# Layer 1's first norms, gates' projection and w_in rows put within the down products, chunk 0's seven projections in a row, and two VectorE steps of the mixer swapped

## The chip, the cores and the metric

One Trainium2 chip, all eight NeuronCores. Each core computes one of the eight sequences and runs the same program; there is no traffic between cores. The metric is device time of the slowest core in microseconds. The work of a core is spread over TensorE (PE, matmuls), VectorE (DVE), ScalarE (ACT), GpSimd (POOL) and SyncE (SP); the last two, and ScalarE at a few places, also issue the DMA transfers.

## The reference

A trunk of two layers over x (8 x 2048 x 1024). Cut to what matters:

```python
for l in range(DEPTH):                          # DEPTH = 2
    mod = silu(c) @ ada_w[l] + ada_b[l]         # shift1, scale1, gate1, shift2, scale2, gate2
    h = rms_norm(x, norm1_g) * (1 + scale1) + shift1
    proj = h @ w_in                             # 1024 -> 2576 columns
    u_pool, r_q, r_k, r_v, r_g, g_q, g_k, g_v, g_a, g_g = split(proj)
    # A: causal pooling; B: retention, rotary q/k, chunks of 128; C: gated linear
    # attention, decay = log_sigmoid(g_a @ gla_wa2 + gla_ba) / 16, chunks of 64
    x = x + gate1 * (concat(A, B * silu(r_g), C * silu(g_g)) @ w_out)
    h = rms_norm(x, norm2_g) * (1 + scale2) + shift2
    u = causal_depthwise_conv(h @ w_up)         # width 3, 5632 columns
    a, g = split(u)
    x = x + gate2 * ((silu(g) * a) @ w_down)
return rms_norm(x, final_g)
```

## The kernel before

x lives transposed in SBUF for the whole program (features on partitions, 8 blocks of 256 tokens, called duos). Every engine has its program written out by hand, in order, and engines meet at counting semaphores (`p_...` raised by TensorE, `a_...` by ScalarE, `v_...` by VectorE, `g_...` by GpSimd, `d_...` by DMAs). Nothing is scheduled by a tool: the order of the calls is the order on each engine.

**Mixer.** One function per engine (`pe_iter`, `act_iter`, `dve_iter`, `pool_iter`) is called for t = -4 (or -2) to 17. In iteration t the engines do the attention of chunk t (128 tokens), the projections of chunk c = t+1, and the output projection of earlier chunks. On TensorE an iteration begins with the scores (L770), then come the decay logits of chunk c (L778), half an output projection (L744), the state product (L807), the outputs (L818, L819), two projections (L735), the cumulative sums of the log decays (L751, L754), three projections, the other half of L744, the pooling (L871), the transposes of q and k (L722), the swish gates' projections, the gates' low-rank input (`pe_ga`, L716, for two chunks at once), the transposes of y (L895) and the pooling's product (L899). The softplus of the logits is made by ScalarE (L1110 to L1113) and split in three bf16 parts by GpSimd (L549 to L553) before L751 can run; ScalarE's exponentials of the sums (L1123 to L1125) follow. VectorE: masked scores (L1398), residual (L1390), on every second iteration the norm products h = xn * a + b (L1406, eight of them), state (L1417), rotary (L1421 to L1425), row sums of squares (L1428), y1 = outputs times reciprocal root (L1431), gated q and k (L1435), y = y1 times swish gate (L1438), copies of transposed q and k (L1444, L1446). GpSimd makes the norm's sums of squares (L590 to L594) and xn (L557 or L583).

**FFN.** Two halves of 1024 tokens (r = 0, 1 in layer 0). In each, 22 up products (L945) with convolution on ScalarE and VectorE and the gate product on GpSimd (L614), then eight down products (L965, two passes of 22 matmuls each, evacuated by L1510). GpSimd issues every w_up, w_down and w_in transfer, all with a cast from float32 to bf16. Three w_down buffers rotate, so w_down m+3 is issued when product m has been computed.

**Layer 1's modulation** is computed beside layer 0's FFN from rows of ada_t that SyncE loads into three rotating buffers (L414): GpSimd multiplies row block i by c (`pool_am`, L600), ScalarE sums it (`act_am`, L1245) and frees the buffer. 24 blocks belong to each half: 19 within the up products, five in the down products.

**The boundary.** Within layer 0's last down products GpSimd also issues the eight w_in transfers of layer 1, and sums of squares and xn of duo 0 are made; the norm products of duo 0 follow product 6. Everything else of layer 1 waits for the last down product: `pe_mixer` for l = 1 calls `pe_iter` from t = -2. In layer 0 the corresponding start is `pe_begin`.

```python
for i in range(43, 48):          # ScalarE and GpSimd, r == 1: after the up products
for k in ((0, 1), (2,), (3,), (4,), (5,), (6,), (7,))[m]:   # GpSimd: w_in rows, after w_down m+3
```

Of the kernel before, what the change touches and what calls it, by code (L numbers as in the profile page):

```python
# [139 lines left out]
def build(nc):  # L140
# [91 lines left out]
    gaT = CB.alloc(256 * 2, BF16)  # L232
    wa2b = CB.alloc(192 * 2, BF16)
# [40 lines left out]
    G = MB.alloc(2 * 4 * 4, F32, "p (s q) -> p s q", s=2)  # L274
# [226 lines left out]
    def pool_mixer(e, l):  # L501
        if l == 0:
            e.wait_ge(p_mod.sem, 16)
        else:
            e.wait_ge(p_dn.sem, 32); e.wait_ge(v_dn.sem, 32)
        for i in range(QN[l], min(QN[l] + 3, QN[l + 1])):
            pool_mod(e, i)
# [8 lines left out]
        for t in range(-2, 18):  # L516
# [20 lines left out]

    def pool_iter(e, l, t):
        g = 16 * l + t
        n = g + 1  # L540
        par = (t + 1) % 2
# [5 lines left out]
        if in_c(t):  # L547
            e.wait_ge(a_sph.sem, n + 1); e.wait_ge(a_spb.sem, n + 1)
            g_sp.up(e.tensor_tensor(spb, spb, sp3[:, 0, :, 0:48], ALU.subtract))  # L549
            e.wait_ge(g_sp.sem, 3 * n + 1)  # L550
            g_sp.up(e.tensor_copy(sp3[:, 1, :, 0:48], spb))
            e.wait_ge(g_sp.sem, 3 * n + 2)
            g_sp.up(e.tensor_tensor(sp3[:, 2, :, 0:48], spb, sp3[:, 1, :, 0:48], ALU.subtract))  # L553
        if st_duo(t - 1) is not None and t < 0:
            du = 8 * l + st_duo(t - 1)
            e.wait_ge(a_rstd.sem, du + 1); e.wait_ge(g_sqs.sem, du + 1)
            g_n1.up(e.tensor_tensor(xn, X[:, du % 8], rstd.unsqueeze(1).broadcast_to([128, KC, 256]), ALU.mult))  # L557
# [15 lines left out]
        if in_c(t):  # L573
# [28 lines left out]
    def pool_ffn(e, l):  # L602
        e.wait_ge(p_wo.sem, 32 * (l + 1)); e.wait_ge(v_x.sem, 64 * (l + 1)); e.wait_ge(a_pm.sem, 16 * (l + 1)); e.wait_ge(g_rbf.sem, 16 * (l + 1))
        for hf in range(2):
# [4 lines left out]
            for j in range(NJ):  # L609
# [5 lines left out]
                if l == 0 and j < 19:  # L615
                    pool_am(e, 24 * hf + j)
# [10 lines left out]
            for m in range(8):  # L627
# [6 lines left out]
                if r == 0 and m == 5:  # L634
                    e.wait_ge(v_n2.sem, 6)
                    for i in range(19, 24):
# [35 lines left out]
    def pe_mixer(e, l):  # L672
# [9 lines left out]
        else:  # L682
            e.wait_ge(v_dn.sem, 32)
        for t in range(0 if l == 0 else -2, 18):
            pe_iter(e, l, t)

    def pe_begin(e):
# [68 lines left out]

    def pe_iter(e, l, t):
# [4 lines left out]
        if in_t(t):  # L762
            e.wait_ge(v_tr.sem, g + 1)
            e.wait_ge(v_y1.sem, g)
            if g == 0:
                e.wait_ge(a_sgr.sem, 1); e.wait_ge(a_sgg.sem, 1)
# [6 lines left out]
        if in_c(t):  # L773
            if t == -1:
                e.wait_ge(d_small.sem, 144 * (l + 1)); e.wait_ge(v_zero.sem, 1)
            e.wait_ge(a_ga.sem, 8 * l + c // 2 + 1)
            e.wait_ge(v_tr.sem, nn(n))
            p_gl.up(e.matmul(ps[6][:, 0:192], gaT[:, 128 * (c % 2):128 * (c % 2) + 128], wa2b, start=True, stop=True))  # L778
# [16 lines left out]
        if len(mods(l, t)):  # L795
            e.wait_ge(v_mod.sem, 2)
# [25 lines left out]
        if st_duo(t - 1) is not None:  # L822
            e.wait_ge(g_sqs.sem, 8 * l + st_duo(t - 1) + 1)
            for b in range(2):
                ins = e.matmul(S01[:, b, :], onesb, sqs[:, 128 * b:128 * b + 128], start=True, stop=True)
            p_st.up(ins)

        if in_c(t):
            if t == -1:
                e.wait_ge(d_win.sem, 128); e.wait_ge(d_cbt.sem, 16)  # L830
# [5 lines left out]
            if g > 0:  # L836
# [112 lines left out]
    def pe_down(e, l, hf):  # L949
        r = 2 * l + hf  # L950
        for m in range(8):
# [9 lines left out]
            else:  # L961
                for tb in range(2):
# [3 lines left out]
                    p_dn.up(ins)  # L966
            if hf == 0 and m < 4:
# [131 lines left out]

    def act_iter(e, l, t):  # L1100
# [436 lines left out]
```

## Time and profile before

| | |
|---|---|
| three runs | 1597.32, 1598.4, 1650.32 us; median 1598.4 |
| profiled execution | 1598.23 us; spans 1583.8 to 1597.0 us, slowest core 4 |
| TensorE busy | 1470.5 us, 92% |
| VectorE, ScalarE, GpSimd busy | 991.5, 822.8, 811.7 us |
| up products L945 | 598.8 us, 2728 matmuls of 380 ns |
| projections L735 | 297.6 us, 1736 matmuls |
| down products L965 | 201.6 us, 904 matmuls |

Busy times of TensorE overlap at their ends (a matmul's duration holds its pipeline, so 380 ns stands for one started about every 216 ns). In a timeline a row is one instruction or a run of equal ones: start and length in us, engine, line of the kernel, operation, output and input; in square brackets how long the engine had stood still before it and what ended that. `issue` means that nothing in the profile explains the wait.

### The profile page before, as it was taken

To read this page: it belongs to the slowest core of one execution; us is meant where nothing else is said; L and a number is where in the kernel's file an instruction comes from. 1 tells how busy PE (TensorE), PEld (TensorE's weight loads), DVE (VectorE), ACT (ScalarE), POOL (GpSimd) and SP (SyncE) were. 2 spreads that over 40 slices of the span, in tenths; PEclk is the share of its full clock that TensorE was granted. 3 is DMA by queue.
4 is the path that set the end of the run, shared out by engine and by line. 5 is a ranking of instruction groups with operands and counts; after the bars stand their busy time and mean duration, and the time that the engine had idled before them with its cause. 6 is when DMAs were issued, how large, how long until landed. Compare 5 with 4: busy or idle time off the path is not lost.

```text
span 1597.0 us, 29592 instructions; the slowest of 8 cores (1583.8 to 1597.0 us)
## 1 busy us (share of the span) xinstructions
PE 1470.5 (92%) x10154; PEld 849.7 (53%) x10239; DVE 991.5 (62%) x1368; ACT 822.8 (52%) x1419; POOL 811.7 (51%) x714
## 2 busy tenths in 40 slices
PE   0479999989999999999897999998999999999998
PEld 0357777764444444444345677776444444444457
DVE  6556776777777327776125677677777632777545
ACT  3365566655666317776116566664554420666432
POOL 3456665565776446776544555556334450334301
PEclk9989999999999999999999999999999999999999
DMA  9973441028767448774781000002644542644362
GB/s 278 187 177 68 77 78 15 2 45 166 155 150 153 81 107 151 150 154 94 134 159 44 2 2 1 2 2 41 103 76 73 79 88 44 109 76 74 48 170 107
DMA packets 40273, 148.60 MB, mean 93 GB/s; under 512 B 5568, under 2 KB 5824, under 8 KB 38208
## 3 DMA queue, kind: packets, MB, share of 16 engines
q0 software_dynamic: 26304, 90.31, 35.2%
q1 hardware_dynamic: 13392, 54.03, 10.5%
q10 hardware_dynamic: 432, 2.36, 0.4%
q8 instruction: 87, 1.43, 0.4%
q14 instruction: 58, 0.48, 0.1%
HBM read 228.58 MB, written 8.39 MB: 148 GB/s over the span
## 4 chain that ended last, share of the span: by engine, by line
PE 73%; DMA 8%; DVE 8%; issue 4%; ACT 4%; POOL 2%; DVEq 0%; ACTq 0%; SPq 0%; POOLq 0%
PE ps L945 35%; PE ps L735 12%; PE ps L965 11%; PE ps L744 5%; PE ps L1024 3%; DMA arena<-w_up 2%; DMA arena<-w_in 2%; DMA arena<-ada_w 2%; DVE arena L1406 1%; PE ps L722 1%; DMA arena<-w_down 1%; DVE arena L1428 1%; PE ps L730 1%; DVE arena L1424 1%; DMA arena<-ada_t 1%
## 5 line engine op out<-in xcount | busy, mean ns | idle before, releaser
L945 PE MATMUL ps<-arena 128*128 128x512 bf16 x2728 | 598.8, 380 | 7.0 <-DMA arena<-w_up 2.7
L945 PEld LDWEIGHTS ps<-arena 128*128 128x128 bf16 x2784 | 272.0, 98 | 333.0 <-issue 5.4
L614 POOL TENSOR_TENSOR arena<-arena 128x1024 bf16<-128x1024 f32 x88 | 207.2, 2354 | 275.2 <-ACT arena L1249 275.2
L1490 DVE SCALAR_TENSOR_TENSOR arena<-ps,arena 128x1023 f32<-128x1023 f32 x176 | 225.7, 1283 | 149.7 <-ACT arena L1241 149.6
L735 PE MATMUL ps<-arena 128*128 128x384 bf16 (+1 forms) x1736 | 297.6, 325 | 1.4 <-ACT arena L1125 1.1
L1491 DVE SCALAR_TENSOR_TENSOR arena<-ps,arena 128x1022 f32<-128x1022 f32 x176 | 225.5, 1281 | 18.4
L735 PEld LDWEIGHTS ps<-arena 128*128 128x128 bf16 x1736 | 166.2, 99 | 89.8 <-issue 8.0
L1241 ACT ACTIVATE arena<-ps,arena 128x1022 f32<-128x1022 f32 (+1 forms) x176 | 212.1, 1205 | 0.2 <-issue 0.2
L965 PE MATMUL ps<-arena 128*128 128x512 bf16 x904 | 201.6, 381 | 6.5 <-DMA arena<-w_down 4.9
L1510 DVE SCALAR_TENSOR_TENSOR arena<-ps,arena 128x512 f32<-128x512 f32 (+2 forms) x80 | 50.7, 642 | 219.2 <-PE ps L965 157.0
L965 PEld LDWEIGHTS ps<-arena 128*128 128x128 bf16 x924 | 90.5, 98 | 114.2 <-issue 8.3
L744 PE MATMUL ps<-arena 128*128 128x256 bf16 x1024 | 123.7, 276 | 9.7 <-ACT arena L1180 6.5
L1240 ACT ACTIVATE arena<-ps,arena 128x1 f32<-128x1 f32 x176 | 52.3, 347 | 145.6 <-PE ps L945 145.6
L600 POOL TENSOR_TENSOR arena<-arena 128x1024 f32<-128x1024 f32 x48 | 112.9, 2360 | 12.9 <-DMA arena<-ada_t 10.3
L744 PEld LDWEIGHTS ps<-arena 128*128 128x128 bf16 x1024 | 100.3, 99 | 26.0 <-issue 10.7
L1249 ACT ACTIVATE arena<-arena 128x1024 f32<-128x1024 f32 x88 | 93.0, 1056 | 13.9 <-DVE arena L1491 13.9
L530 POOL TENSOR_TENSOR arena<-arena 128x2048 f32<-128x2048 f32 x16 | 73.7, 4605 | 24.0 <-DVE arena L1381 15.0
L577 POOL COPY arena<-arena 128x192 bf16<-128x192 bf16 x64 | 34.1, 560 | 99.9 <-DVE arena L1435 99.9
L1237 ACT COPY arena<-ps 128x2 f32<-128x2 f32 x88 | 14.2, 162 | 133.9 <-PE ps L945 133.9
L1390 DVE SCALAR_TENSOR_TENSOR arena<-ps,arena 128x256 f32<-128x256 f32 x128 | 55.4, 476 | 34.8 <-PE ps L744 34.8
L1245 ACT ACTIVATE arena<-arena 128x1024 f32<-128x1024 f32 x48 | 50.7, 1057 | 45.3 <-POOL arena L600 45.3
L1024 PE MATMUL ps<-arena 128*128 128x128 bf16 (+2 forms) x657 | 70.3, 268 | 2.8 <-DMA arena<-w_down 2.5
(189 smaller groups left out, 1895.7 us busy)
## 6 DMA issues: line engine op xcount, KB each, us to landing
arena<-w_up POOLq DMA_DIRECT2D x88, 512.0 KB, 6.5
arena<-ada_t SPq DMA_DIRECT2D x48, 512.0 KB, 4.1
arena<-w_down POOLq DMA_DIRECT2D x32, 704.0 KB, 9.4
arena<-w_in POOLq DMA_DIRECT2D x16, 644.0 KB, 19.2
arena<-ada_w SPq DMA_DIRECT2D x16, 512.0 KB, 15.6
arena<-ada_w POOLq DMA_DIRECT2D x32, 256.0 KB, 6.7
outT<-arena SPq DMA_DIRECT2D x7, 1024.0 KB, 3.9
arena<-xT SPq DMA_DIRECT2D x6, 1024.0 KB, 7.1
```

The source lines that it names most:

```text
L530: g_n2.up(e.tensor_tensor(dst, X[:, du], rstd.unsqueeze(1).broadcast_to([128, KC, 256]), ALU.mult))
L600: g_am.up(e.tensor_tensor(adar[i % 3], adar[i % 3], crow, ALU.mult))
L614: g_act.up(e.tensor_tensor(actb[:, j, :], Y[:, j % 2, 0, :], Y[:, j % 2, 1, :], ALU.mult))
L735: ins = e.matmul(ps[bank][:, 0:c1 - c0], hT[:, c // 2 % 2, k, 128 * (c % 2):128 * (c % 2) + 128], Win[:, k, c0:c1], start=(k == 0), stop=( ...
L744: ins = e.matmul(ps[4 + b][:, 256 * i:256 * i + 256], Wout[:, k, (m0 + i) * 128:(m0 + i + 1) * 128], yT[:, (t - 2) // 2 % 2, k, :], start= ...
L945: ins = e.matmul(pair(u)[:, 512 * tb:512 * tb + 512], wu[:, J % 3, k, 128 * q:128 * q + 128], src[:, k, :], start=(k == 0), stop=(k == KC ...
L965: ins = e.matmul(ps[6 + tb], w[:, j, :], actb[:, j, 512 * tb:512 * tb + 512], start=(j == 0), stop=(j == NJ - 1))
L1024: ins = e.matmul(b[:, 0:w_], w[:, j, :], actb[:, j, c0:c0 + w_], start=(j == 0), stop=(j == NJ - 1))
L1241: a_y.up(e.activation(Y[:, j % 2, q, 2 * hf:1024], pair(u)[:, 2 * hf:1024], AF.Identity, bias=col(("cb", l), ch, 1), scale=c2))
L1249: a_silu.up(e.activation(Y[:, J % 2, 1, :], Y[:, J % 2, 1, :], AF.Silu))
L1490: chain(e, e.scalar_tensor_tensor(Yb[:, 1:1024], P[:, 0:1023], col(("cw", l), 44 + ch, 1), Yb[:, 1:1024], ALU.mult, ALU.add))
L1491: v_conv.up(e.scalar_tensor_tensor(Yb[:, 2:1024], P[:, 0:1022], col(("cw", l), ch, 1), Yb[:, 2:1024], ALU.mult, ALU.add))
```

## The change

It has six parts.

1. In `dve_iter` the gated q and k stand ahead of y1.
2. In both layers chunk 1's logits, softplus, split and cumulative sums are made before the scores of chunk 0 (`pe_second`, `act_gate` and `pool_gate` called for n + 1 at t = -1), into other PSUM places; chunk 1's first three projections too, in layer 1 as they were in layer 0.
3. The norm products of duo 1 (`dve_h`) move from iteration 0 to iteration -1 (layer 0) and into the down products (layer 1).
4. Three more ada_t blocks of each half are taken within the up products (22 rather than 19).
5. Within layer 0's last down products: w_in rows two by two at product 1 and so the last after product 5's other work; duo 0's sums, xn and norm products earlier, duo 1's added; the gates' low-rank projection of duo 0 between the two passes of product 7.
6. Layer 1 starts with `pe_begin_again`: chunk 0's seven projections in a row, with logits and sums among them, in other PSUM banks.

```diff
     def pool_mixer(e, l):
...
         else:
             e.wait_ge(p_dn.sem, 32); e.wait_ge(v_dn.sem, 32)
+            for t in range(-2, 0):
+                pool_iter(e, l, t)
...
     def pool_iter(e, l, t):
-        if in_c(t):
...
+        if in_c(t) and c != 1:
+            pool_gate(e, n)
...
             g_kp.up(ins)
+            if c == 0:
+                pool_gate(e, n + 1)
...
-                if l == 0 and j < 19:
+                if l == 0:
                     pool_am(e, 24 * hf + j)
...
                 if r == 1 and m < 7:
-                    for k in ((0, 1), (2,), (3,), (4,), (5,), (6,), (7,))[m]:
+                    for k in ((0, 1), (2, 3), (4,), (5,), (6,), (7,), ())[m]:
                         pool_win(e, 1, k)
-                if r == 1 and m == 0:
-                    for i in range(43, 48):
+                if r == 1 and m == 1:
+                    for i in range(46, 48):
                         pool_am(e, i)
-                if r == 1 and m in (3, 4):
-                    pool_iter(e, 1, m - 7)
-            if r == 1:
-                pool_sqs(e, 9)
+                if r == 1 and m in (2, 3):
+                    pool_iter(e, 1, m - 6)
+                if r == 1 and m == 4:
+                    pool_sqs(e, 9)
+                if r == 1 and m == 5:
+                    pool_n1(e, 9)
...
+    def pe_begin_again(e):
+
+        e.wait_ge(d_small.sem, 288); e.wait_ge(a_ga.sem, 9); e.wait_ge(v_conv.sem, 88)
+        p_gl.up(e.matmul(ps[0][:, 0:192], gaT[:, 0:128], wa2b, start=True, stop=True))
+        pe_proj(e, 0, 256, 640, 5, p_qkr)
+        pe_proj(e, 0, 1792, 2176, 3)
+        pe_proj(e, 0, 1408, 1792, 4, p_qkg)
+        e.wait_ge(v_dn.sem, 32)
+        p_gl.up(e.matmul(ps[7][:, 0:192], gaT[:, 128:256], wa2b, start=True, stop=True))
+        pe_cs(e, 16, ps[1], 0)
+        pe_proj(e, 0, 640, 1024, 2, p_v)
+        pe_proj(e, 0, 0, 256, 6, p_u)
+        e.wait_ge(a_e1.sem, 17)
+        pe_proj(e, 0, 1024, 1408, 0, p_gr)
+        e.wait_ge(a_eb.sem, 17)
+        pe_proj(e, 0, 2192, 2576, 1, p_gg)
+
+    def pe_second(e, l):
+        e.wait_ge(v_rb.sem, 16 * l + 1)
+        pe_proj(e, 1, 256, 640, 5, p_qkr)
...
+        pe_tr(e, 16 * l)
+        e.wait_ge(a_v.sem, 16 * l + 1)
+        pe_proj(e, 1, 640, 1024, 2)
+        pe_proj(e, 1, 1792, 2176, 3, p_v)
+        e.wait_ge(v_tr.sem, 16 * l + 1)
+        pe_cs(e, 16 * l + 1, ps[6], 192)
...
+                    if r == 1 and m == 6 and tb == 0:
+                        e.wait_ge(a_ln.sem, 9)
+                        pe_st(e, 9)
+                    if r == 1 and m == 7 and tb == 0:
+                        e.wait_ge(d_win.sem, 128); e.wait_ge(v_h.sem, 9)
+                        pe_ga(e, 0, ps[5])
...
-            if r == 1 and m in (3, 4):
+            if r == 1 and m == 3:
                 e.wait_ge(v_conv.sem, 88)
-                pe_iter(e, 1, m - 7)
+                pe_st(e, 8)
...
     def act_iter(e, l, t):
...
+        if c == 0:
+            act_gate(e, n + 1, ps[7][:, 0:192])
...
-                if l == 0 and 1 < j < 21:
+                if l == 0 and j > 1:
                     act_am(e, 24 * hf + j - 2)
...
     def dve_iter(e, l, t):
...
+        if in_c(t):
+            e.wait_ge(p_qkg.sem, n + 1); e.wait_ge(a_eb.sem, n + 1)
+            v_qkg.up(e.tensor_tensor(qkt[:, 8:16, 0:48], ...
         if in_t(t):
             e.wait_ge(a_rs.sem, g + 1)
             v_y1.up(e.tensor_tensor(...
-        if in_c(t):
-            e.wait_ge(p_qkg.sem, n + 1); e.wait_ge(a_eb.sem, n + 1)
-            v_qkg.up(e.tensor_tensor(qkt[:, 8:16, 0:48], ...
...
+        if t == -1 and l == 0:
+            dve_h(e, l, 1)
...
-                if r == 1 and m == 6:
+                if r == 1 and m == 3:
                     e.wait_ge(a_am.sem, 48)
                     mod_finish(e, 1, 0, 48, modsum)
                     mod_derive(e, 1, 0)
-                    dve_iter(e, 1, -4)
-                    dve_iter(e, 1, -3)
+                if r == 1 and m in (4, 6):
+                    dve_h(e, 1, m // 2 - 2)
```

What that does to the order on the engines, at three places. On VectorE, in each mixer iteration with both an attention chunk and a projected chunk (rotary, row sums, y1 from ps01, gated q and k from ps45, y), before and then changed:

```order
L1425 TENSOR_TENSOR arena<-arena 128x8x24
L1428 TENSOR_REDUCE arena<-arena 128x8
L1431 TENSOR_TENSOR arena<-ps01,arena 128x768
L1435 TENSOR_TENSOR arena<-ps45,arena 128x8x48
L1438 TENSOR_TENSOR arena<-arena 128x768
```

```order
L1466 TENSOR_TENSOR arena<-arena 128x8x24
L1469 TENSOR_REDUCE arena<-arena 128x8
L1472 TENSOR_TENSOR arena<-ps45,arena 128x8x48
L1475 TENSOR_TENSOR arena<-ps01,arena 128x768
L1479 TENSOR_TENSOR arena<-arena 128x768
```

The gated q and k now stand between the row sums and y1.

On TensorE, from layer 0's last down pass to layer 1's first transposes (L965 and L997 the down passes, L716 and L749 the gates' low-rank input, L735 and L768 projections, L751/L754 and L784/L787 the cumulative sums, L722 and L755 the transposes), before and then changed:

```order
L965 MATMUL ps7<-arena 128x512 x22
L716 MATMUL ps45<-arena 32x256 x8
L778 MATMUL ps6<-arena 128x192
L825 MATMUL ps01<-arena 128x128 x2
L735 MATMUL ps45<-arena 128x384 x8
L735 MATMUL ps23<-arena 128x384 x8
L751 MATMUL ps6<-arena 128x192 x3
L754 MATMUL ps6<-arena 128x1 x6
L735 MATMUL ps23<-arena 128x384 x8
L735 MATMUL ps6<-arena 128x256 x8
L735 MATMUL ps45<-arena 128x384 x8
L722 MATMUL ps6<-arena 128x128 x8
```

```order
L749 MATMUL ps45<-arena 32x256 x8
L997 MATMUL ps7<-arena 128x512 x22
L719 MATMUL ps01<-arena 128x192
L768 MATMUL ps45<-arena 128x384 x8
L768 MATMUL ps23<-arena 128x384 x8
L768 MATMUL ps45<-arena 128x384 x8
L724 MATMUL ps7<-arena 128x192
L784 MATMUL ps01<-arena 128x192 x3
L787 MATMUL ps01<-arena 128x1 x6
L768 MATMUL ps23<-arena 128x384 x8
L768 MATMUL ps6<-arena 128x256 x8
L768 MATMUL ps01<-arena 128x384 x16
```

The low-rank input is ahead of the last down pass, three projections stand between the logits and the sums, and the swish gates' projections come before any transpose.

On GpSimd, from the small transfers at the end of the up products through the down products of layer 0's second half (L600 and L607 the ada_t products, L590 to L594 and L597 to L601 sums of squares, L557 and L542 xn), before and then changed:

```order
L499 DMA arena<-w_down 128x2816
L468 DMA arena<-w_in 128x2576 x2
L600 TENSOR_TENSOR arena<-arena 128x1024 x5
L499 DMA arena<-w_down 128x2816
L468 DMA arena<-w_in 128x2576
L499 DMA arena<-w_down 128x2816
L468 DMA arena<-w_in 128x2576
L499 DMA arena<-w_down 128x2816
L468 DMA arena<-w_in 128x2576
L590 TENSOR_TENSOR arena<-arena 128x1024
```

```order
L499 DMA arena<-w_down 128x2816
L468 DMA arena<-w_in 128x2576 x2
L499 DMA arena<-w_down 128x2816
L468 DMA arena<-w_in 128x2576 x2
L607 TENSOR_TENSOR arena<-arena 128x1024 x2
L499 DMA arena<-w_down 128x2816
L468 DMA arena<-w_in 128x2576
L597 TENSOR_TENSOR arena<-arena 128x1024
L599 TENSOR_TENSOR arena<-arena 128x512
L601 TENSOR_TENSOR arena<-arena 128x256
```

The second w_down of this stretch is no longer behind ada_t products, and two of these are left of five.

## Rows read from the trace of the kernel before

**Rows 1.** The page's first line.

```profile
span 1597.0 us, 29592 instructions; the slowest of 8 cores (1583.8 to 1597.0 us)
```

**Rows 2.** The page's part 4, the chain that ended last, by engine.

```profile
PE 73%; DMA 8%; DVE 8%; issue 4%; ACT 4%; POOL 2%; DVEq 0%; ACTq 0%; SPq 0%; POOLq 0%
```

**Rows 3.** Waits of TensorE, layer 0's mixer, 105 to 345: total, times, longest.

```profile
PE ps L722 <- DVE arena L1435: 3.5, 5, 1.2
```

**Rows 4.** Waits of TensorE, layer 1's mixer, 880 to 1100.

```profile
PE ps L722 <- DVE arena L1435: 5.2, 7, 1.0
```

**Rows 5.** Timelines of VectorE and TensorE, layer 1, iterations 3 and 4.

```profile
911.80 0.96 DVE L1431 TENSOR_TENSOR arena<-ps,arena 128x768 f32<-128x768 f32 x1 [0.91 <-ACT arena L1136]
...
915.12 0.84 DVE L1446 COPY arena<-ps 64x512 bf16<-64x512 bf16 x2
...
917.13 0.60 PE L770 MATMUL ps<-arena 128*128 128x256 bf16 x4
...
923.41 3.63 PE L735 MATMUL ps<-arena 128*128 128x384 bf16 x24
...
926.37 0.94 DVE L1428 TENSOR_REDUCE arena<-arena 128x8 f32<-128x768 f32 x1
928.22 0.96 DVE L1431 TENSOR_TENSOR arena<-ps,arena 128x768 f32<-128x768 f32 x1 [0.91 <-ACT arena L1136]
929.09 0.55 DVE L1435 TENSOR_TENSOR arena<-ps,arena 128x384 bf16<-128x384 f32 x1
...
929.78 0.61 PE L722 MATMUL ps<-arena 128*128 128x128 bf16 x8 [0.68 <-DVE arena L1435]
```

**Rows 6.** Timeline of TensorE, 785 to 878: last down products, layer 1's first iterations.

```profile
790.40 11.13 PE L965 MATMUL ps<-arena 128*128 128x512 bf16 x44 [4.89 <-DMA arena<-w_down]
...
801.48 28.65 PE L965 MATMUL ps<-arena 128*128 128x512 bf16 x129
...
845.97 0.60 PE L770 MATMUL ps<-arena 128*128 128x256 bf16 x4
...
848.83 2.76 PE L735 MATMUL ps<-arena 128*128 128x384 bf16 x16
...
853.51 0.41 PE L751 MATMUL ps<-arena 128*128 128x192 bf16 x3 [1.92 <-POOL arena L553]
...
853.91 5.31 PE L735 MATMUL ps<-arena 128*128 128x384 bf16 x24
...
864.03 0.60 PE L770 MATMUL ps<-arena 128*128 128x256 bf16 x4
...
877.37 0.61 PE L722 MATMUL ps<-arena 128*128 128x128 bf16 x8 [1.34 <-DVE arena L1435]
```

**Rows 7.** Timeline of GpSimd's queue in the same down products.

```profile
759.47 0.60 POOL L499 DMA_DIRECT2D arena<-w_down  x1
...
776.62 2.35 POOL L600 TENSOR_TENSOR arena<-arena 128x1024 f32<-128x1024 f32 x1 [8.51 <-DMA arena<-ada_t]
...
781.74 0.59 POOL L499 DMA_DIRECT2D arena<-w_down  x1
```

**Rows 8.** DMA issues between 781 and 782: count, KB, us from issue to landing.

```profile
arena<-w_down POOLq DMA_DIRECT2D x1, 704.0 KB, 8.4
```

**Rows 9.** Busy time by stretch: PE, PEld, DVE, ACT, POOL, PEclk, DMA share, GB/s.

```profile
785.00:790.00 5.00, 0.46 (x2) 0.01 (x1) 0.75 (x1) 0.09 (x1) 3.43 (x4) 1.00 1.03 159
...
810.00:815.00 5.00, 4.95 (x24) 2.24 (x23) 0.75 (x1) 0.00 (x0) 0.00 (x0) 1.00 1.04 174
```

**Rows 10.** Timeline of TensorE, layer 0, iterations 0 and 1.

```profile
91.00 0.41 PE L751 MATMUL ps<-arena 128*128 128x192 bf16 x3 [0.98 <-POOL arena L553]
...
92.59 3.42 PE L735 MATMUL ps<-arena 128*128 128x256 bf16 x16 [1.05 <-ACT arena L1125]
...
98.20 0.61 PE L722 MATMUL ps<-arena 128*128 128x128 bf16 x8 [1.76 <-DVE arena L1435]
...
116.38 0.61 PE L722 MATMUL ps<-arena 128*128 128x128 bf16 x8 [0.57 <-DVE arena L1435]
```

More of the change, by code:

```diff
@@ L503, in pool_mixer @@
             e.wait_ge(p_mod.sem, 16)
+            for i in range(3):
+                pool_mod(e, i)
         else:
             e.wait_ge(p_dn.sem, 32); e.wait_ge(v_dn.sem, 32)
-        for i in range(QN[l], min(QN[l] + 3, QN[l + 1])):
-            pool_mod(e, i)
+            for t in range(-2, 0):
+                pool_iter(e, l, t)
         for k in (2, 3, 4):
@@ L515, in pool_mixer @@
             e.wait_ge(d_tab.sem, 32); e.wait_ge(a_trig.sem, 2)
-        for t in range(-2, 18):
+        for t in range(-2 if l == 0 else 0, 18):
             pool_iter(e, l, t)
@@ L546, in pool_iter @@
                                    fac.unsqueeze(1).unsqueeze(3).broadcast_to([128, 2, 8, 24]), ALU.mult))
-        if in_c(t):
[L548 to L557, printed above, removed]
+        if in_c(t) and c != 1:
+            pool_gate(e, n)
+        if st_duo(t - 1) is not None and t < 0 and not (l == 1 and t == -1):
+            pool_n1(e, 8 * l + st_duo(t - 1))
         if 13 <= t < 16:
@@ L682, in pe_mixer @@
         else:
-            e.wait_ge(v_dn.sem, 32)
-        for t in range(0 if l == 0 else -2, 18):
+            pe_begin_again(e)
+        pe_second(e, l)
+        for t in range(18):
             pe_iter(e, l, t)
@@ L755, in pe_cs, with pe_st @@
         p_cs.up(ins)
+    def pe_st(e, du):
+        e.wait_ge(g_sqs.sem, du + 1)
+        for b in range(2):
+            ins = e.matmul(S01[:, b, :], onesb, sqs[:, 128 * b:128 * b + 128], start=True, stop=True)
+        p_st.up(ins)
     def pe_iter(e, l, t):
@@ L764, in pe_iter @@
             e.wait_ge(v_y1.sem, g)
[L765 to L766 removed]
+            if t == 0:
+                e.wait_ge(a_sgr.sem, 16 * l + 1); e.wait_ge(a_sgg.sem, 16 * l + 1)
             if st_duo(t - 2) is not None:
@@ L822, in pe_iter @@
         if st_duo(t - 1) is not None:
[L823 to L826, printed above, removed]
+            pe_st(e, 8 * l + st_duo(t - 1))
         if in_c(t):
-            if t == -1:
-                e.wait_ge(d_win.sem, 128); e.wait_ge(d_cbt.sem, 16)
             e.wait_ge(v_h.sem, 8 * l + c // 2 + 1)
@@ L1117, in act_iter @@
             act_n2sq(e, l, 3)
-        if st_duo(t - 1) is not None and n != 0:
+        if st_duo(t - 1) is not None and c != 0:
             act_rstd(e, 8 * l + st_duo(t - 1))
@@ L1216, in act_ffn @@
                 if l == 0:
-                    for i in range(19, 24):
+                    for i in range(20, 24):
                         act_am(e, i)
             elif l == 0:
-                for i in range(43, 48):
+                for i in range(44, 48):
                     act_am(e, i)
@@ L1400, in dve_iter @@
             dve_wo(e, l, t, 0)
-        if t == -3 or (t >= 0 and ga_duo(t) is not None):
-            du = 0 if t == -3 else ga_duo(t)
-            e.wait_ge(g_n1.sem, 8 * l + du + 1); e.wait_ge(p_gg.sem, nn(16 * l + 2 * du - 2)); e.wait_ge(p_ga.sem, nn(8 * l + du - 1))
-            for k in range(KC):
-                ins = e.tensor_scalar(hT[:, du % 2, k, :], xn[:, k, :], a12[:, l, 0, k:k + 1], modT[:, l, k:k + 1], ALU.mult, ALU.add)
-            v_h.up(ins)
+        if t == -3 or (t > 0 and ga_duo(t) is not None):
+            dve_h(e, l, 0 if t == -3 else ga_duo(t))
         if in_t(t):
```

85 lines of the change are left out of this document (47 added, 38 removed).

## The prediction

> **What bounds the kernel now.** I read the page first: the slowest core spans 1597.0 us, the fastest 1583.8 [rows 1], and the chain that ended last is 73% TensorE, 8% DMA, 8% VectorE [rows 2]. So a microsecond is won only where TensorE stands still, and I looked for its waits stage by stage. In the up and down products of the FFN it has next to none; the change leaves that arithmetic alone. The waits are in three places. (a) In the mixers' steady part, the list of waits has one entry that recurs: the transposes of q and k (L722) for VectorE's gated q,k (L1435), 3.5 us in layer 0 [rows 3] and 5.2 us in layer 1 [rows 4]. (b) In layer 0's first iteration. (c) In the stretch from the down products of layer 0's second half to layer 1's second chunk, which holds a stall on w_down and many small ones.
>
> **Part 1, the swapped order on VectorE.** Rows 5 show why the stall of (a) exists. In iteration 4 the 24 projection matmuls start at 923.41 and end about 927.0, the row sums (L1428) end at 927.31, and then VectorE waits 0.91 us for ScalarE's reciprocal root before y1 (L1431, 928.22); the gated q,k comes behind it, and TensorE stands 0.68 us. With the gated q,k first it fits in those 0.91 us (it takes 0.55), ends at 927.9, and TensorE, free at 929.1, doesn't wait; y1 still starts at 928.2. Nothing new ends last: y, the copies and the next scores follow as before. The price of the swap is where the 24 matmuls end no earlier than the root: in iteration 3 y1 starts at 911.80, just as they end, so y1 comes 0.5 us later, but y, which follows both, does not. Layer 1: the seven waits of [rows 4], 5.2 us, all go. Layer 0: 3.5 [rows 3] less the one of iteration 1 (0.57, [rows 10]), where the matmuls themselves end last: 2.9 us. In iteration 1 of layer 1 the wait is 1.34 [rows 6], and I take 1.0 of it: the gated q,k must still follow the matmuls, and its length leaves some 0.3. Sum of part 1: 9.1. Its bounds: 0 if another wait takes each place, 9.4 if all goes.
>
> **Part 2, layer 0's start.** Chunk 1's logits, softplus (ScalarE, GpSimd) and cumulative sums move ahead of the first scores, under the projections of chunk 1, and duo 1's eight norm products leave the first iteration for the gap before it. What goes is the wait for the split (0.98), the wait for the decay exponentials behind it (1.05) and, since VectorE reaches the rotary part sooner, most of 1.76 before the transposes [rows 10]: 3.8 at most, 2.0 if the last stays. Against it: ScalarE's softplus for chunk 1 now stands ahead of the swish, about 1.3 us, and ends some microseconds before anything waits for it, because TensorE is in chunk 1's projections until 87; and the three modulation weights that iteration 1 needs are asked for earlier by about as much. I take 3.3.
>
> **Part 3, from the down products to layer 1.** Before, GpSimd's five leftover ada_t products wait for transfers (the fourth stands 8.51 us) and w_down 4, behind them on GpSimd's queue, is issued at 781.74 [rows 7]. It lands 8.4 us later [rows 8]; TensorE, whose pass before ended at 785.5, stands 4.89 and then runs its first matmuls slowly: 44 in 11.13 us, where two passes take 9.5 (six take 28.65 [rows 6]), so 1.6 more. Now three of the five are within the up loop, where GpSimd has time, and the other two find their transfers landed.
> The new count, from 785.5: seven passes at 4.75 are 33.3 (818.7), the gates' projection 0.4, the last pass 4.75: 823.9. Then chunk 0: six projections of 384 columns at 1.3 (16 matmuls in 2.6 after the tail [rows 6]) and one of 256 at 0.9 are 8.7; chunk 1's three are 3.9; two cumulative sums 1.1, transposes 0.45, logits 0.2, and 0.3 that the first split is late: 14.6, so iteration 0's scores at 838.5. Before they were at 845.97. Iteration 0 lasted 18.06 (864.03 less 845.97); out of it go 16 projections (2.6), the gap before the cumulative sums (from 851.4 to 853.51, 2.1), the sums (0.4), 8 projections (1.3), and the slow 24 (5.31 for 3.63: 1.7) [rows 5, 6]: 10.0 remain. Scores of iteration 1 at 848.6 instead of 864.03: 15.4 us.
> The DMA queue takes some back. Thirteen transfers (five w_down, eight w_in) must now pass between 761.8 (w_down 3 was issued at 759.47 [rows 7]; one ada_t product of 2.35 now precedes it) and the gates' projection at 818.7, which needs all of w_in. The first lands after 8.4 [rows 8], at 770.2; the other twelve are 8.2 MB at the 159 to 174 GB/s of a full queue [rows 9], 47 to 51 us: 817 to 821.5. w_down 5, seventh in the row, lands at 793.7 to 796 and is wanted at 794.9. So the stall is 0 to 3 us; I take 1.5, and part 3 gives 13.9.
> The Trainium skill (HBM Reference, Specifications) says that a core gets about 358 GB/s from HBM when its neighbour streams too. The thirteen transfers read 17.8 MB in float32, which by that figure would be 50 us, an estimate, and the queue would be through before it is wanted, with no stall and 1.5 us more gained; I keep to the rows' rate.
>
> **Sum.** 9.1 + 3.3 + 13.9 = 26.3 us. The profiled execution took 1598.2 us, 0.2 below the median of the three runs shown (1598.4), so the sum gives 1571.9: **1572 us**. The other edits (a wait ahead of the modulation products, the tile G moved, table entries) are taken at nothing: what they wait for has long happened. The slow cores are those with the long stall (the fastest is 13 us ahead [rows 1]), so all may come closer together.
>
> **Rivals.**
> - *The queue is late.* If w_in and w_down land 4.5 us apart rather than 4.1, the last is there at 824.2 and TensorE stands 5.5 us before the gates' projection, then restarts slowly (1.6 as above): 5.6 more than in my sum, 1578; at 4.8 apart 1581. For it: the margin of w_down 5 is nil. Against it: no ada_t shares the queue any more. The Trainium skill has a rule on this side (SBUF — State Buffer, SBUF: two separate sides): while VectorE runs a two-port instruction GpSimd cannot write descriptors, and the norm products now fall just as w_down 7 is issued; the backlog in front of that transfer should cover it. Chance 0.18.
> - *The clock pays too.* My sum leaves three slow restarts of TensorE at the two starts as they are; each is worth about the 1.7 us of [rows 6]. If the denser start keeps the clock up through them, and no transfer is late, 5 to 6.5 more go: 1566. Chance 0.12, two thirds of it beyond 2%.
> - *The swap gives nothing.* The freed 0.7 us comes back as a wait a few instructions on (for the second stage, L895, or the copies of q and k). For it: iteration 0 and 1 are tight on VectorE. Against: the copies end at 915.96 and the scores start at 917.13 [rows 5], 1.2 us of slack. Time 1572 + 9 = 1581. Chance 0.08.
> - *Slower.* The gated product, now ahead of y1, holds VectorE until TensorE's 24 matmuls end. If they ended later than the root by more than the 1.2 us of slack, y and the q,k copies would come late and the next scores with them, in all 28 steady iterations. It decides from 1.2 + 26/28 = 2.1 us of lateness on; at the whole length of the 24 (3.6 us) it would cost 28 x 2.4 = 67 us less the 26, so 1639. For it: only the order of the program. Against: the rows have the 24 ending before, or with, the root. Chance 0.03.
> - *The change doesn't do what it says:* w_down 4 still waits on ada_t because the transfer for the 47th product is asked for late. Then 6.5 of the 13.9 stay: 1578. Chance 0.04, within the range.
>
> **How the numbers follow.** Forecast 0.55 (1569 to 1576), the rivals as given. 2% of 1598 is 32 us, about what a measurement of this kernel can tell from no change; so faster means below 1566.4, and that is two thirds of the second rival, 0.08, and 0.02 for parts unseen: 0.10. Slower 0.03. The rest, 0.87, is within 2%. The range reaches from the second rival to the first and third: 1565 to 1582.
>
> **What would show it.** TensorE's waits at the transposes for the gated q,k gone or under 0.3 us, y1 not later by more than 0.5; w_down 4 issued near 766.5 and no TensorE stall at the fifth pair of down products; the granted clock full there; w_in landed by about 820, with a wait at the gates' projection under 3 us; seven projections in a row without a gap; in layer 1, 64.6 us from the end of the fourth pair of down products to iteration 1's scores, which were 78.5 (785.5 to 864.03). It is wrong if a wait for DMA of more than 3 us stands within the down products, or if the second stage waits for y.

## The result, and the profile after

The changed kernel takes 1642.1 us (median), 1639.6 to 1642.1 in its fast runs. Now and then the cores of one die run at a lower granted clock and longer (1663.8 us in one run of this kernel); such runs are left out of every comparison here. Against the kernel before the ratio is 1.0272, 95% interval 1.0247 to 1.0296: 2.7% slower. I had said 1572, with 3% for slower. The page's first line and the chain, beside [rows 1, 2]:

```profile
span 1640.6 us, 29775 instructions; the slowest of 8 cores (1626.9 to 1640.6 us)
...
PE 77%; DMA 9%; DVE 7%; issue 3%; ACT 2%; POOL 1%; DVEq 0%; SPq 0%; ACTq 0%; POOLq 0%
```

The chain's shares alone hide it, because VectorE's share is lower than before (7% against 8%). So I cut the time by stage. From the timeline of each core I took the start of the scores' matmuls of some iterations and wrote down the differences, as the median of the eight cores (us):

| kernel | L0 0 to 1 | L0 1 to 3 | L0 3 to 15 | L0 15 to L1 1 | L1 1 to 15 | from there to the end |
|---|---|---|---|---|---|---|
| before | 15.2 | 38.4 | 198.4 | 519.8 | 233.4 | 496.6 |
| after | 11.0 | 47.7 | 221.6 | 507.7 | 259.8 | 496.6 |
| e1_unswapped | 12.6 | 38.3 | 198.5 | 508.5 | 234.1 | 496.7 |
| e2_swap_only | 14.4 | 45.1 | 221.4 | 518.4 | 261.5 | 496.5 |
| e3_norm_after_y | 11.2 | 41.8 | 196.5 | 507.1 | 231.6 | 496.5 |
| e4_norm_in_quarters | 11.0 | 41.2 | 199.5 | 506.9 | 234.8 | 496.6 |
| e5_swap_even_only | 11.2 | 40.8 | 196.6 | 506.6 | 231.2 | 496.1 |
| e6_mod_later | 10.9 | 36.4 | 196.5 | 506.8 | 231.6 | 496.3 |
| e7_norm_before_kp | 10.9 | 42.7 | 200.9 | 506.8 | 243.8 | 496.2 |
| e8_both | 11.0 | 37.2 | 196.6 | 507.0 | 231.7 | 496.6 |

(L0 and L1 are the two layers, the numbers behind them iterations of the mixer.) The two stages that parts 2 and 3 were meant for did get shorter, by 4.2 and 12.1 us. The steady mixers, where the swap was to win 9, lost 9.3 + 23.2 + 26.4 = 58.9. Not all of the 9.3 belongs to the swap: in iteration 1 of layer 0 TensorE also waits for ada_w, 3.4 to 6.1 us on the eight cores (median 4.4), where the kernel before waited 0.8 at most. TensorE's waits in layer 1's mixer, 900 to 1130 (total, times, longest), show where:

```profile
PE ps L927 <- DVE arena L1479: 20.7, 6, 4.3
PE ps L777 <- ACT arena L1219: 2.8, 1, 2.8
PE ps L749 <- DVE arena L1429: 2.0, 5, 0.5
```

The recurring wait of [rows 4] is gone, as predicted, and another four times as large is there: the transposes of y (L927) for VectorE's y (L1479, L1438 before). The costliest groups of VectorE say what happened to y; the first line is after, the second before (busy, mean ns of one, idle before it):

```profile
L1479 DVE TENSOR_TENSOR arena<-arena 128x768 bf16<-128x768 f32 x32 | 78.7, 2461 | 9.9 <-DVE arena L1475 9.9
```

```profile
L1438 DVE TENSOR_TENSOR arena<-arena 128x768 bf16<-128x768 f32 x32 | 30.8, 963 | 0.6 <-DVE arena L1431 0.6
```

It is the same instruction, on the same data, and its mean is 2.5 times as long. Asking for that line alone gives its spread and who waited for it:

```profile
L1479 DVE TENSOR_TENSOR arena<-arena x32: 957/974/4944, 98.2 to 1149.2; 128x768 bf16<-128x768 f32 x32
...
  PE ps L927: 42.0, 13
```

The minimum and median are near those before (947 and 948 ns there), the maximum is 4944 ns. So some are long and most are not: twelve take 4.93 or 4.94 us, and each of the twelve starts 0.38 or 0.39 us after GpSimd's norm product (L542). The timelines of VectorE, GpSimd and TensorE at one of the long ones (layer 1, iteration 3):

```profile
934.75 0.56 DVE L1472 TENSOR_TENSOR arena<-ps,arena 128x384 bf16<-128x384 f32 x1 [1.00 <-PE ps L768]
935.23 0.95 DVE L1475 TENSOR_TENSOR arena<-ps,arena 128x768 f32<-128x768 f32 x1
936.48 4.94 DVE L1479 TENSOR_TENSOR arena<-arena 128x768 bf16<-128x768 f32 x1 [0.31 <-DVE arena L1475]
...
935.50 0.64 POOL L584 COPY arena<-arena 128x192 bf16<-128x192 bf16 x2 [4.19 <-DVE arena L1472]
936.10 4.51 POOL L542 TENSOR_TENSOR arena<-arena 128x2048 f32<-128x2048 f32 x1
...
936.93 1.46 PE L768 MATMUL ps<-arena 128*128 128x384 bf16 x8
941.67 0.49 PE L927 MATMUL ps<-arena 128*128 128x128 bf16 x6 [3.28 <-DVE arena L1479]
...
942.12 2.16 PE L768 MATMUL ps<-arena 128*128 128x384 bf16 x8
944.07 1.06 PE L809 MATMUL ps<-arena 128*128 128x256 bf16 x4
```

And the same place before the change:

```profile
911.80 0.96 DVE L1431 TENSOR_TENSOR arena<-ps,arena 128x768 f32<-128x768 f32 x1 [0.91 <-ACT arena L1136]
912.67 0.55 DVE L1435 TENSOR_TENSOR arena<-ps,arena 128x384 bf16<-128x384 f32 x1
913.14 0.95 DVE L1438 TENSOR_TENSOR arena<-arena 128x768 bf16<-128x768 f32 x1
...
913.41 1.17 POOL L577 COPY arena<-arena 128x192 bf16<-128x192 bf16 x2 [5.00 <-DVE arena L1435]
914.55 4.52 POOL L583 TENSOR_TENSOR arena<-arena 128x2048 f32<-128x2048 f32 x1
```

Both GpSimd instructions are released by the gated q and k. Before, the gated q and k stood directly ahead of y, so y (913.14) began ahead of GpSimd's copy (913.41). Now y1 stands between them, the copy and the norm product come first (936.10 against 936.48), and y ends at 941.42, 0.8 us after the norm product. y1 itself, which reads PSUM and one SBUF operand, isn't slowed by the copy that runs beside it (0.95). Before, it was GpSimd that waited: its copy took 1.17 rather than 0.64. The Trainium skill states this as a rule (SBUF — State Buffer, SBUF: two separate sides): the port pair that VectorE and GpSimd share is an exclusive lock, which a VectorE instruction with two SBUF inputs and a GpSimd instruction that reads SBUF take for their whole length, and the one that starts second stands still. These rows agree with it: y starts 0.38 us after the norm product and ends 0.8 after it, the copy that starts 0.27 after y is the one that is long, and y1 with its one SBUF input isn't slowed. That it is a port that keeps them apart no run here shows; that they keep each other out is what the experiments test.

TensorE pays twice. It stands 3.28 us, and then it starts slowly: the eight projection matmuls take 2.16 instead of the 1.46 of 936.93, and the scores 1.06 instead of 0.60. The busy time by stretch has the granted clock behind the busy time of the five engines (1.00 is the level of 2.4 GHz; 0.67 is a mean over both levels):

```profile
933.00:936.00 3.00, 3.00 (x26) 2.31 (x24) 2.00 (x3) 1.19 (x4) 0.50 (x2) 1.00 0.00 0
938.00:941.00 3.00, 0.39 (x3) 0.00 (x1) 3.00 (x1) 1.03 (x3) 3.00 (x2) 1.00 0.00 0
941.70:944.70 3.00, 3.00 (x19) 1.87 (x20) 2.15 (x6) 0.69 (x2) 0.41 (x1) 0.67 0.00 0
```

GpSimd has a norm product in the odd iterations 1 to 11 of each layer, 12 in all. Without the 4.4 us for ada_w the 58.9 are 54.5, 4.5 each; the wait for y is 20.7 us in six waits in each layer, so 3.45 each, and the slow restart 1.2 at the place shown (0.7 and 0.46): 4.6 together. (The thirteenth wait of the 42.0 is 0.6 us, elsewhere.)

### The profile page after: what moved, and what is told of

It reads as the page before. It is cut to its first block, busy times and chain, and to the rows that moved or that the text cites. A ratio compares the mean times of both kernels' runs of the same rounds, so it can differ in the third digit from the quotient of the medians.

```text
span 1640.6 us, 29775 instructions; the slowest of 8 cores (1626.9 to 1640.6 us)
## 1 busy us (share of the span) xinstructions
PE 1491.0 (91%) x10239; PEld 855.5 (52%) x10239; DVE 1036.8 (63%) x1368; ACT 822.7 (50%) x1419; POOL 807.5 (49%) x714
## 4 chain that ended last, share of the span: by engine, by line
PE 77%; DMA 9%; DVE 7%; issue 3%; ACT 2%; POOL 1%; DVEq 0%; SPq 0%; ACTq 0%; POOLq 0%
PE ps L977 35%; PE ps L768 15%; PE ps L997 11%; PE ps L777 5%; DVE arena L1479 4%; PE ps L1062 3%; DMA arena<-w_in 2%; DMA arena<-w_up 2%; DMA arena<-ada_w 2%; DMA arena<-w_down 2%; PE ps L927 1%; PE ps L809 1%; DVE arena L1475 1%; PE ps L763 1%; PE ps L845 1%
## 5 line engine op out<-in xcount | busy, mean ns | idle before, releaser
L768 PE MATMUL ps<-arena 128*128 128x384 bf16 (+1 forms) x1736 | 305.2, 330 | 0.0
L768 PEld LDWEIGHTS ps<-arena 128*128 128x128 bf16 x1736 | 168.6, 101 | 91.7 <-issue 13.1
L1280 ACT ACTIVATE arena<-ps,arena 128x1022 f32<-128x1022 f32 (+1 forms) x176 | 212.2, 1206 | 0.0
L997 PE MATMUL ps<-arena 128*128 128x512 bf16 x924 | 201.4, 379 | 2.3 <-DMA arena<-w_down 1.7
L997 PEld LDWEIGHTS ps<-arena 128*128 128x128 bf16 x924 | 90.1, 98 | 109.5 <-issue 3.4
L777 PE MATMUL ps<-arena 128*128 128x256 bf16 x1024 | 123.9, 276 | 8.7 <-ACT arena L1219 5.5
L607 POOL TENSOR_TENSOR arena<-arena 128x1024 f32<-128x1024 f32 x48 | 113.0, 2357 | 2.6 <-DVE arena L1420 2.6
L777 PEld LDWEIGHTS ps<-arena 128*128 128x128 bf16 x1024 | 100.6, 99 | 26.1 <-issue 10.4
L1288 ACT ACTIVATE arena<-arena 128x1024 f32<-128x1024 f32 x88 | 93.0, 1057 | 11.7 <-DVE arena L1534 11.7
L1479 DVE TENSOR_TENSOR arena<-arena 128x768 bf16<-128x768 f32 x32 | 78.7, 2461 | 9.9 <-DVE arena L1475 9.9
L532 POOL TENSOR_TENSOR arena<-arena 128x2048 f32<-128x2048 f32 x16 | 73.7, 4607 | 22.9 <-DVE arena L1420 15.0
L546 POOL TENSOR_TENSOR arena<-arena 128x192 f32<-128x192 f32 x32 | 17.8, 557 | 131.0 <-ACT arena L1141 131.0
L542 POOL TENSOR_TENSOR arena<-arena 128x2048 f32<-128x2048 f32 x16 | 72.1, 4506 | 16.3 <-ACT arena L1228 16.3
```

What stands on the lines that cost most here:

```text
L532: g_n2.up(e.tensor_tensor(dst, X[:, du], rstd.unsqueeze(1).broadcast_to([128, KC, 256]), ALU.mult))
L607: g_am.up(e.tensor_tensor(adar[i % 3], adar[i % 3], crow, ALU.mult))
L768: ins = e.matmul(ps[bank][:, 0:c1 - c0], hT[:, c // 2 % 2, k, 128 * (c % 2):128 * (c % 2) + 128], Win[:, k, c0:c1], start=(k == 0), stop=( ...
L777: ins = e.matmul(ps[4 + b][:, 256 * i:256 * i + 256], Wout[:, k, (m0 + i) * 128:(m0 + i + 1) * 128], yT[:, (t - 2) // 2 % 2, k, :], start= ...
L997: ins = e.matmul(ps[6 + tb], w[:, j, :], actb[:, j, 512 * tb:512 * tb + 512], start=(j == 0), stop=(j == NJ - 1))
L1280: a_y.up(e.activation(Y[:, j % 2, q, 2 * hf:1024], pair(u)[:, 2 * hf:1024], AF.Identity, bias=col(("cb", l), ch, 1), scale=c2))
```

## Experiments

Theory (**lock**): y stands still because GpSimd's norm product starts first and both need the same port pair. Rivals: the loss belongs to the moved start of layer 1 or the clock; y is late for its own inputs; both engines merely share a bandwidth.

**e1_unswapped**, the changed kernel without the swap:

```diff
-        if in_c(t):
-            e.wait_ge(p_qkg.sem, n + 1); e.wait_ge(a_eb.sem, n + 1)
...
         if in_t(t):
             e.wait_ge(a_rs.sem, g + 1)
...
+        if in_c(t):
+            e.wait_ge(p_qkg.sem, n + 1); e.wait_ge(a_eb.sem, n + 1)
...
```

> The changed kernel with VectorE's y1 (L1473) put back ahead of the gated q and k (L1472); layer 0's start, the down products and layer 1's start stay as changed. Theory (lock): the loss is the y product, which reads two SBUF operands and stands still while GpSimd's 4.51 us norm product runs, since the swap lets GpSimd start that product first. Then the y product is back to a mean near 0.96 us x32 (from 2.46), TensorE's wait for it at L927 nearly goes (from 42 us), TensorE's waits at the transposes of q and k return (3.5 us in layer 0, 5.2 in layer 1), and the time is the time before less the two other parts as the traces measured them, 4.1 and 15.4: 1577 to 1580. Rival (the moved start of layer 1, GpSimd's split softplus, or the granted clock costs the 42 us): the time stays at 1636 to 1645.

Measured: 1585.8 us, ratio 0.9939 (0.9922 to 0.9956). y's group is back at its old size:

```profile
L1479 DVE TENSOR_TENSOR arena<-arena 128x768 bf16<-128x768 f32 x32 | 30.6, 956 | 0.6 <-DVE arena L1472 0.6
```

The swap carries the whole loss: 56 us go with three lines. The other parts keep less than I expected, and the time lies above my 1577 to 1580. The 4.1 and 15.4 were the differences on core 4, the slowest one before; on the median core of this run the two stages gain 2.6 and 11.3 (table).

**e2_swap_only**, the kernel before with the two blocks exchanged:

> The kernel before with the swap on VectorE alone: gated q and k ahead of y1. Theory (lock): the y product's mean rises from 0.96 us to about 2.4 (near 4.9 in the iterations where GpSimd has a norm product, 1, 3 to 11 of each layer), TensorE waits for it in these, both mixers grow by 27 to 30 us each, and the time is 1652 to 1660. Rival (the swap is worth the 0 to 9.4 us of my sum, and the loss comes from the other parts): 1588 to 1600, y's mean near 1 us.

Measured: 1654.2 us, ratio 1.0364 (1.0344 to 1.0385). y's group:

```profile
L1438 DVE TENSOR_TENSOR arena<-arena 128x768 bf16<-128x768 f32 x32 | 80.9, 2528 | 9.9 <-DVE arena L1434 9.9
```

So the swap costs 57 us by itself, with nothing else changed. The first rivals fall: neither the start of layer 1 nor the changed GpSimd work is needed for it. The lower granted clock (0.98 on average, 0.99 before) comes with the swap in both kernels and is gone in e1, so it goes with the waits for y and not with the other parts.

**e3_norm_after_y**, only GpSimd's order in time changed, the swap kept:

```diff
         if st_duo(t - 1) is not None and t > 0:
+            e.wait_ge(v_y.sem, g + 1)
             pool_n1(e, 8 * l + st_duo(t - 1))
```

> The changed kernel, but in the iterations 1, 3 to 11 of both layers GpSimd starts the norm product (L542, 4.51 us) only once the y product of that iteration has ended. Theory (lock): y is 0.95 to 1.2 us again, no TensorE wait at L927 for it of more than 0.5 us, the norm product starts 1 to 1.5 us later and its reader (VectorE's h, two iterations' worth of slack) doesn't wait; the swap's gain stands: 1566 to 1574. Rival 1 (y is late because its own inputs are late, not for GpSimd): y's start and the time stay, 1638 to 1646. Rival 2 (the norm product is itself short of slack): y fast, but VectorE waits at h, 1580 to 1600.

Measured: 1579.7 us, ratio 0.9900 (0.9880 to 0.9920). The line of y (now L1480):

```profile
L1480 DVE TENSOR_TENSOR arena<-arena x32: 957/958/1216, 96.5 to 1087.9; 128x768 bf16<-128x768 f32 x32
...
  POOL arena L542: 18.9, 12
```

One added wait takes 62 us off. y starts no earlier relative to its inputs (0.31 after y1, as in the slow kernel) and is fast, so its inputs weren't the cause. GpSimd waits 18.9 us in 12 places and VectorE's h hardly waits for it (0.5 us in all). The time is some 6 us above what I expected; two of TensorE's waits on core 0, in 84 to 145 and in 850 to 1080, are about as long together. The first is tested in e6, the second by no kernel here:

```profile
PE ps L672 <- DMA arena<-ada_w: 3.4, 3, 1.9
```

```profile
PE ps L750 <- DVE arena L1430: 3.1, 5, 0.6
```

**e4_norm_in_quarters**, the norm product as four instructions, the swap kept:

```diff
-        g_n1.up(e.tensor_tensor(xn, X[:, du % 8], rstd.unsqueeze(1).broadcast_to([128, KC, 256]), ALU.mult))
+        for a in range(4):
+            ins = e.tensor_tensor(xn[:, 2 * a:2 * a + 2], X[:, du % 8, 2 * a:2 * a + 2], rstd.unsqueeze(1).broadcast_to([128, 2, 256]), ALU.mult)
+        g_n1.up(ins)
```

> The changed kernel, with GpSimd's norm product as four instructions on a quarter of the columns each (about 1.15 us each), same result. Theory (lock, held for one instruction and handed over between them): y waits for one quarter at most, 0.95 to 2.2 us instead of 4.9, TensorE's wait at L927 falls below 10 us in all, time 1568 to 1590. Rival (both engines share the bandwidth of SBUF and y is slowed for as long as GpSimd works, in however many instructions; or GpSimd's next quarter gets in first every time): y stays near 4.9 and the time at 1636 to 1650.

Measured: 1585.3 us, ratio 0.9936 (0.9919 to 0.9953). The line of y, and the two engines at one of the 12 places:

```profile
L1481 DVE TENSOR_TENSOR arena<-arena x32: 957/959/1705, 96.4 to 1092.0; 128x768 bf16<-128x768 f32 x32
...
  PE ps L929: 3.1, 4
```

```profile
931.23 1.70 DVE L1481 TENSOR_TENSOR arena<-arena 128x768 bf16<-128x768 f32 x1 [0.31 <-DVE arena L1477]
...
930.85 5.67 POOL L543 TENSOR_TENSOR arena<-arena 128x512 f32<-128x512 f32 x4
```

y's longest falls from 4.94 to 1.70 while the same bytes are moved beside it. The four quarters take 4.94 together where no y falls among them and 5.67 here; the second of them is the long one, 1.98 for 1.26. So y waits for the first quarter and the second quarter waits for y: the time is handed over between instructions. With a shared bandwidth y would have stayed slow as long as GpSimd had work; that rival falls.

**e5_swap_even_only**, the swap only where no norm product follows: in the odd iterations 1 to 11 (`0 < t < 12 and t % 2 == 1`) the old order.

> The changed kernel with the swap kept only where GpSimd has no norm product behind the gated q and k: in the iterations 1, 3 to 11 of each layer y1 is ahead again. Theory (lock): y stays at 0.95 to 1.2 us in all 32, TensorE's wait at L927 is gone, and the time lies between the unswapped kernel (1585.8) and the one whose norm product waits for y (1579.7): 1577 to 1586. Rival (y slow for another reason that comes with the swap anywhere): over 1600.

Measured: 1577.2 us, ratio 0.9879 (0.9859 to 0.9898). y is 947 to 1206 ns in all 32. It does as well as the kernel with the wait, without one.

**e6_mod_later**, e3 with the modulation products of iteration 1 of layer 0 moved on TensorE (and VectorE's wait set from 20 to 22 of them):

```diff
-        if len(mods(l, t)):
+        if len(mods(l, t)) and t != 1:
...
                 pe_proj(e, c, 256, 640, 5, p_qkr)
+            if t == 1:
+                for i in mods(l, t):
+                    e.wait_ge(d_mod[i % 3].sem, 16 * (i // 3 + 1))
+                    pe_mod(e, MODPS(i), modring[i % 3], cact)
```

> The kernel with the norm product behind y (1579.7), and besides in iteration 1 of layer 0 the three modulation products of TensorE moved from ahead of the second stage to behind the first eight projection matmuls. There TensorE stood 3.4 us for three transfers of ada_w, on core 0. Theory (part 2's gain was spent in this wait): that wait goes, iteration 1 of layer 0 is 2.5 to 3.5 us shorter and the time is 1576 to 1578. Rival (the time comes back as a wait for the second rotary part or for the decay sums a few instructions on): 1579 to 1581.

Measured: 1575.8 us, ratio 0.9876 (0.9856 to 0.9895). The wait for ada_w is down to 0.4 us at most, and the stage 1 to 3 takes 36.4 us (41.8 in e3, 38.4 before). So the gain of part 2 had been spent in this wait. The time is 3.9 below e3's and 0.2 outside the 1576 to 1578 I gave; the two intervals overlap a little, and it is the stage that shows the gain.

**e7_norm_before_kp**, the swap kept and GpSimd's norm product moved ahead of its copy of k, so that it meets another VectorE instruction:

```diff
+        if st_duo(t - 1) is not None and t > 0:
+            pool_n1(e, 8 * l + st_duo(t - 1))
         if in_c(t):
             e.wait_ge(v_rot.sem, n + 1); e.wait_ge(v_qkg.sem, n + 1); e.wait_ge(p_ds.sem, nn(n))
...
-        if st_duo(t - 1) is not None and t > 0:
-            pool_n1(e, 8 * l + st_duo(t - 1))
```

> The changed kernel (swap kept), with GpSimd's norm product ahead of its copy of k (L584) instead of behind it, so that it starts about 111 rather than 116 in iteration 1 of layer 0, without waiting for the gated q and k. Theory (lock, whichever starts first): y is 0.95 to 1.3 us, but the two sums of the rotary part (L1465, L1466, both operands in SBUF) now stand still for up to 4 us of the product instead; of that the wait for TensorE's last projections hides most (0.99 us before L1472, and 1.42 before the row sums), so 1 to 2 us are lost in each of the 12 iterations: 1590 to 1605. Rival (the loss is tied to y and its data, not to who starts first): y stays near 4.9 us and the time at 1636 to 1645.

Measured: 1599.3 us, ratio 1.0023 (1.0012 to 1.0033). VectorE and GpSimd in one such iteration:

```profile
933.55 4.67 DVE L1466 TENSOR_TENSOR arena<-arena 128x192 bf16<-128x192 f32 x1
938.14 0.94 DVE L1469 TENSOR_REDUCE arena<-arena 128x8 f32<-128x768 f32 x1
...
941.25 0.96 DVE L1479 TENSOR_TENSOR arena<-arena 128x768 bf16<-128x768 f32 x1 [0.31 <-DVE arena L1475]
...
933.37 4.63 POOL L542 TENSOR_TENSOR arena<-arena 128x2048 f32<-128x2048 f32 x1
```

A sum of 192 columns, 0.35 us at its shortest, takes 4.67, and y is 0.96. On this core one of the two rotary sums stands still like this at seven of the twelve norm products. At the other five the product runs beside row sums, gated q and k, and y1, which have at most one SBUF input, and these keep their 0.95, 0.56 and 0.95 us; y, which in three of the five starts just before the product ends, takes 1.26 to 1.35. The long time isn't a property of y; it falls on a VectorE instruction with two SBUF operands that comes second. Against e3 this place costs 20 us.

**e8_both**, e5 with the modulation products moved as in e6:

> The changed kernel with the two mends together: the swap only in iterations without a norm product (1577.2 alone), and in iteration 1 of layer 0 the three modulation products behind the first eight projection matmuls. If the two are independent, as the lock and the ada_w wait are by my account, the second takes 3 to 5 us from TensorE's iterations 1 and 2 of layer 0 here too: 1572 to 1575. Rival (both kernels end at the same next bound): 1576 to 1578.

Measured: 1574.8 us, ratio 0.9870 (0.9853 to 0.9886): the fastest of all, 1.3% under the kernel before and 67 us under the change as made. It is 2.4 us below e5 and 1.0 below e6, less than their intervals tell apart. The table does show the second mend at work: the stage 1 to 3 takes 37.2 us, and 40.8 in e5.

## Why the prediction was wrong

**Part 1 is the step that failed**, in the sentences "y, which follows both, does not" and "Nothing new ends last". I asked when y's inputs come, and not what runs on the neighbour engine when y starts. The swap lets the gated q and k end earlier, which releases GpSimd's copy and norm product ahead of y. It was to give 9.1 us and costs 57 by itself (e2). The sign that I had named for this, the second stage waiting for y, is there: 42.0 us. The rows that show it were in the trace before: y at 913.14 and GpSimd at 913.41, 0.27 us apart, and one of the rotary sums (L1424) with a longest time of 4.6 us for a median of 0.36. I used the same section of the Trainium skill for descriptors only and passed over its rule on two SBUF inputs, which spoke against this change.

**The size of the swap where nothing stands in its way.** The stalls of [rows 3, 4] did go, but for one of 0.6 us in layer 0. From e1 to e3 layer 1's steady part gains 2.5 us (5.2 forecast) and layer 0's 2.0 (2.9 forecast, on a slightly longer stretch). In layer 1 half of it comes back a few instructions on, at the low-rank projection for VectorE's residual sums (3.1 us, L750 in e3): the rival "the swap gives nothing" was half right there.

**Part 2** forecast 3.3; the first iteration got 4.2 shorter. What the sum left out stands one stage on. I wrote that the modulation weights "are asked for earlier by about as much", and that was nearly so: in the median of the cores the three transfers are issued 1.6 us earlier (94.8 to 93.2) for scores that start 2.5 earlier (102.3 to 99.8). But the first of them lands 9.3 us after its issue instead of 5.2, so later than before. The three on core 1, before and then changed:

```profile
DMA to landing us min/median/max: 5.0/5.7/6.4
```

```profile
DMA to landing us min/median/max: 9.9/10.5/11.3
```

The changed kernel waits 4.5 us for them on that core; e6 shows that this is the gain given back. SyncE's transfers of w_out and xT now start at 90.91 rather than 86.91 there, 4 us ahead of ada_w and not 8; that they slow it is likely, and no run here tries it.

**Part 3** forecast 13.9, made on the slowest core. On that core (4) the stage went from 524.5 to 509.1, 15.4; on the median core it gained 12.1. The working itself held for core 4: from the end of the fourth pair of down products to iteration 1's scores it takes 65.7 us, against 78.5 before and 64.6 forecast. The stall I took at 1.5 us is 1.6 there and 1.7 on core 1, at w_down, and on the other six cores no wait for a transfer shows in the down products. Core 1:

```profile
826.86 14.40 PE L997 MATMUL ps<-arena 128*128 128x512 bf16 x66 [1.72 <-DMA arena<-w_down]
...
850.80 0.40 PE L749 MATMUL ps<-arena 128*32 128x256 bf16 x8
851.14 4.92 PE L997 MATMUL ps<-arena 128*128 128x512 bf16 x22
855.90 0.25 PE L719 MATMUL ps<-arena 128*128 128x192 bf16 x1
855.98 4.06 PE L768 MATMUL ps<-arena 128*128 128x384 bf16 x24
```

The gates' projection at 850.80 didn't wait for w_in, and the down products ran at the full granted clock (1.00 in every stretch from 786 to 856). The queue moved 164 to 172 GB/s between 815 and 841, within the 159 to 174 that the sum used. So "The queue is late" didn't come true, nor did the change fail to do what it says. The size was off because the sum was made against a slow core. Before, the stall for w_down was 4.9 us on core 4 and 1.5 to 5.0 on the eight, and six of the eight took only 71 to 74 us over the stretch that took core 4 78.5; all are now at 64 to 66. What is left of the 15.4, some 2.6, lies ahead of the stretch, where core 4 had stood 2.7 us for w_up, which my sum had not in it: luck. With the swap out, parts 2 and 3 are worth 11 us (e1), not 17.2.

**The rival "Slower"** gave 1639 and stands close to the result by accident. Its mechanism, VectorE held by TensorE's 24 matmuls until the root is long past, isn't what happened: in the iteration shown y1 starts at 935.23, directly behind the gated q and k, and takes its normal 0.95, and y starts 0.31 us after it, as in e3. Its engine was right and its reason wrong, and its chance of 0.03 rested on that reason.

What stays open: TensorE's one long wait for ScalarE (L777 for L1219, 2.8 us in the rows above, 3.3 in layer 1 of e1) stands with and without the swap, and no kernel here tries it. Nor does one separate part 2 from part 3; their shares are read from the stages alone.

## What to carry to other kernels

Before an instruction of VectorE with two SBUF operands is moved, or anything ahead of it that releases GpSimd, look at which of the two engines starts first, and by how little; here the order of two starts 0.27 us apart was worth 57 us. Keep long GpSimd instructions (4.5 us) away from such operations by a wait on them, by their place, or by cutting them in pieces, and keep the swap only where none follows. When work is moved earlier, check when each transfer that it needs will land, and not only when it is issued, and make the sum on the median core as well as on the slowest.

## What the hardware showed that I had not expected

VectorE's instruction with two SBUF operands stands still until a GpSimd instruction that started first has ended and doesn't slow down in proportion: 0.95 to 4.94 us for 768 columns, 0.35 to 4.67 for 192, with 4.5 to 4.6 us of GpSimd beside them each time. The engine's timeline shows it as busy, so that no list of waits names GpSimd; only the spread of one line's durations does. It works both ways (GpSimd's copy took 1.17 for 0.64 while y ran), and it changes hands between two GpSimd instructions that follow each other without a gap (y at 1.70 us in e4, the quarter behind it 1.98 for 1.26).
